# Half a unit of weights more ahead, a first gather in parts, another order of units, places compared out of PSUM, and eight idle products

**Profiler page.** One profiled execution on the slowest core, in us unless ns is written; L12 is line 12 of the kernel. 1 busy time (PEld: TensorE's weight loads), 2 busy tenths in 40 slices (PEclk: granted clock), 3 DMA queues, 4 the chain that ended last, 5 costly groups with the idle time before them and its releaser, 6 DMA issues.

```text
span 1112.9 us, 11976 instructions
## 1 busy us (share of the span) xinstructions
PE 963.0 (87%) x4728; PEld 489.6 (44%) x4728; DVE 408.7 (37%) x712; ACT 261.8 (24%) x637; POOL 157.1 (14%) x107
## 2 busy tenths in 40 slices
PE   8999999999999999999999999966575757575856
PEld 7644444447887447545444445413131313131312
DVE  6759888856622113253632303202010202020201
ACT  3594968414421012322211112000000000000000
POOL 0956776750000000000000000000000000000000
PEclk9999999999999999999999999988887889888788
DMA  9443242352244446543223678999999999999998
GB/s 357 181 151 141 87 152 102 124 189 88 77 151 151 151 151 232 198 160 130 80 114 144 256 319 320 429 425 426 426 428 429 426 430 425 429 428 426 429 427 336
DMA packets 29486, 292.87 MB, mean 263 GB/s; under 512 B 8448, under 2 KB 9344, under 8 KB 10624
## 3 DMA queue, kind: packets, MB, share of 16 engines
q1 hardware_dynamic: 28352, 292.19, 64.8%
q10 hardware_dynamic: 1088, 0.05, 0.1%
HBM read 291.18 MB, written 1.05 MB: 263 GB/s over the span
## 4 chain that ended last, share of the span: by engine, by line
PE 65%; DMA 32%; ACT 1%; DVE 1%; issue 1%; SPq 0%; DVEq 0%; ACTq 0%
DMA mem<-in_experts 32%; PE psum L308 16%; PE psum L313 11%; PE psum L320 11%; PE psum L327 8%; PE psum L1517 3%; PE psum L763 2%; PE psum L775 1%; PE psum L1835 1%; PE psum L1549 1%; PE psum L801 1%; PE psum L862 1%; PE psum L786 1%; PE psum L1534 1%; PE psum L850 1%; PE psum L1498 1%
## 5 line engine op out<-in xcount | busy, mean ns | idle before, releaser
L1517 PE MATMUL psum<-mem 128*32 128x512 f32 x1016 | 146.8, 708 | 85.2 <-DMA mem<-in_experts 84.4
L320 PE MATMUL psum<-mem,hT 128*128 128x512 f32 x288 | 126.8, 596 | 0.5 <-issue 0.5
L308 PE MATMUL psum<-mem,hT 128*128 128x512 f32 x288 | 126.0, 594 | 0.1
L1517 PEld LDWEIGHTS psum<-mem 128*32 128x32 f32 x1016 | 30.6, 119 | 183.8 <-DMA mem<-in_experts 121.0
L320 PEld LDWEIGHTS psum<-mem,hT 128*128 128x128 f32 x288 | 55.7, 196 | 65.8 <-issue 65.8
L308 PEld LDWEIGHTS psum<-mem,hT 128*128 128x128 f32 x288 | 54.1, 190 | 66.5 <-issue 66.4
L313 PE MATMUL psum<-mem 128*128 128x512 f32 x160 | 69.9, 593 | 0.6 <-ACT mem L1786 0.6
L1544 PE MATMUL psum<-mem 128*32 128x512 f32 x256 | 45.7, 853 | 19.6 <-DMA mem<-in_experts 16.9
L313 PE MATMUL psum<-mem,hT 128*128 128x512 f32 x128 | 58.8, 602 | 3.8 <-ACT mem L1786 3.8
L327 PE MATMUL psum<-hT,mem 128*128 128x256 f32 x256 | 57.6, 382 | 0.0
L308 PE MATMUL psum<-mem 128*128 128x512 f32 x128 | 55.3, 592 | 0.0
(11 more groups left out here) (366 smaller groups left out, 1279.5 us busy)
## 6 DMA issues: line engine op xcount, KB each, us to landing
mem<-in_experts SPq DMA_DIRECT2D x87, 2048.0 KB, 35.7
mem<-in_front SPq DMA_DIRECT2D x39, 2048.0 KB, 7.6
mem<-in_experts SPq DMA_DIRECT2D x17, 1024.0 KB, 34.1
mem<-in_front SPq DMA_DIRECT2D x2, 1024.0 KB, 10.4
xn<-in_xT SPq DMA_DIRECT2D x1, 1024.0 KB, 7.2
mem<-in_ssm_b SPq DMA_DIRECT2D x2, 512.0 KB, 12.6
mem<-in_ssm_c SPq DMA_DIRECT2D x2, 512.0 KB, 17.9
xres<-in_x SPq DMA_DIRECT2D x1, 1024.0 KB, 9.6
```

The costliest lines, as they stand in the source:

```text
L308: ins = pe.matmul(dst, lhs[:, k, P * i:P * i + P], w[:, k, c0:c0 + 512], start=(k == 0), stop=(k == nk - 1))
L320: ins = pe.matmul(dst, tokens[:, k, i], w[:, k, :], start=(k == 0), stop=(k == KD - 1))
L1517: ins = pe.matmul(banks[m // 4][32 * q:32 * q + 32, :], xgT[:, k, 32 * q:32 * q + 32], w[q][:, FF * kk:FF * kk + FF], start=(k == 0), stop ...
```

**Starting point.**

| what | value |
|---|---|
| time, median of 3 runs | 1114.55 us (1114.36 to 1116.03) |
| time of the profiled execution | 1114.65 us |
| its span in the trace | 1112.9 us |
| mean granted TensorE clock | 0.94 |
| busy: PE, DVE, ACT, POOL | 87%, 37%, 24%, 14% of the span |
| DMA | 292.87 MB, 263 GB/s over the span |
| chain that ended last | PE 65%, DMA 32% |

**Computes.**

```python
def hier_moe(xn, w_rg, b_rg, w_re, b_re, w1, w3, w2):
    g_logits = xt @ w_rg + b_rg
    g_sel = argmax(g_logits); g_w = max(softmax(g_logits))
    e_logits = (xt @ w_re + b_re).reshape(T, N_GROUPS, EXPERTS_PER_GROUP)
    e_in_group = e_logits of the chosen group
    top_v, top_i = lax.top_k(e_in_group, TOP_K)
    e_w = softmax(top_v) * g_w
    ...
    def run_block(tok, w, e):
        xb = x_pad[tok]
        hid = silu(xb @ w1[e]) * (xb @ w3[e])
        return (hid @ w2[e]) * w[:, None]
    ...
    # x = x + sum of the blocks' rows at their tokens
```

**Patch.**

- Half of unit 1 (two of its four experts) is loaded to two places outside the ring: 1,024 columns of `area`, once the last transposed sums are read, and 1,024 columns of the constants that hold the first block's masks. The left half of unit 11 takes the half of slot 0 so freed, ahead of use.
- The units of w1 and w3 are ordered by rows: w1 rows 0 to 3, w3 rows 0 to 3, then w1 and w3 rows 4 to 7 (in blocks of 128).
- The first gather goes to bank 2 for k = 0, 1 and bank 4 for k = 2, 3, with a copy for each; k = 4 to 7 are gathered after the third unit.
- The place is compared in PSUM: `upper` has 1024 subtracted on its diagonal, the slots are lowered by 1024, and the product with `aexp` is left out.
- Eight idle products in place of ten; the first half of the logits has its own signal; in each group the first sum goes between w2's units and the second between the halves of the last unit.

```diff
-    put("upper", p <= np.arange(P)[None, :])
+    put("slots", np.arange(1, 33) - PLACE0)
+    put("upper", (p <= np.arange(P)[None, :]) - PLACE0 * np.eye(P))
...
+        second_sides = [area[:, 12032:13056], con[:, CONST_AT["mask0"][0]:CONST_AT["mask0"][0] + 1024]]
...
         def load_ahead(sp, slot):
-            sp.dma_start(ring[:, slot, :], A["experts"][0, slot + 1]).then_inc(slot_loaded[slot], 16)
+            if slot:
+                sp.dma_start(ring[:, slot, :], A["experts"][0, slot + 1]).then_inc(slot_loaded[slot], 16)
+            else:
+                sp.dma_start(ring[:, 0, 2048:4096], A["experts"][0, 1, :, 2048:4096]).then_inc(slot_loaded[0], 16)
+                sp.dma_start(ring[:, 0, 0:2048], A["experts"][0, UNITS - 1, :, 0:2048]).then_inc(left_loaded, 16)
+
+        def load_second(sp, side):
+            sp.dma_start(second_sides[side], A["experts"][0, 1, :, 1024 * side:1024 * side + 1024]).then_inc(second_loaded, 16)
...
-                act.wait_ge(unit_used, it * UNITS + 4)
+                act.wait_ge(unit_used, it * UNITS + 6)
...
-            for n in range(10):
+            for n in range(8):
                 pe.matmul(banks[6][:, 0:256], ident, con[:, 0:256], start=True, stop=True)
...
                 def gather(ks):
                     for k in ks:
+                        bank = banks[2 if soon and k < 2 else 4 + k // 4]
                         for i in range(2):
-                            ins = pe.matmul(banks[4 + k // 4][:, P * (k % 4):P * (k % 4) + P], xn[:, i, P * k:P * k + P],
+                            ins = pe.matmul(bank[:, P * (k % 4):P * (k % 4) + P], xn[:, i, P * k:P * k + P],
                                             sel_[:, P * i:P * i + P], start=(i == 0), stop=(i == 1))
-                        if k % 4 == 3:
+                        if k % 4 == 3 or soon and k == 1:
                             ins.then_inc(gather_full, 1)
-                soon = first and it == 0
-                gather(range(6 if soon else KD))
-                pe.wait_ge(xg_low, it + 1)
+                gather(range(4 if soon else KD))
+                pe.wait_ge(xg_low, 1 if soon else it + 2)
                 for m in range(8):
-                    if m == 2:
-                        if soon:
-                            gather(range(6, KD))
+                    if soon and m == 1:
+                        pe.wait_ge(xg_low, 2)
+                    if soon and m == 3:
+                        pe.wait_ge(shifted, 3)
+                        gather(range(4, KD))
+                    if m == 4:
                         pe.wait_ge(xg_high, it + 1)
                     w = expert_unit(it, half, m)
                     for kk in range(2):
-                        k = 2 * (m % 4) + kk
+                        k = 4 * (m // 4) + 2 * (m % 2) + kk
...
-                pe.wait_ge(selT_ready, it + 1)
-                pe.wait_ge(y_low, it + 1)
-                for n in range(2):
-                    add_up(n)
+                    if m == 9:
+                        pe.wait_ge(selT_ready, it + 1)
+                        pe.wait_ge(y_low, it + 1)
+                        add_up(0)
                 for side, bank in enumerate((3, 1)):
+                    if side:
+                        add_up(1)
...
-            step(dve.tensor_tensor(place[:, :, 0:EXPERTS], aexp, banks[5][:, 0:64].rearrange("p (i n) -> p i n", i=2), ALU.mult))
+            counted = banks[5][:, 0:64].rearrange("p (i n) -> p i n", i=2)
...
-            select(slice(0, GROUP_OF)).then_inc(sel_ready, 1)
+            select(slice(0, GROUP_OF), counted).then_inc(sel_ready, 1)
+            dve.tensor_copy(place[:, :, 0:EXPERTS], counted).then_inc(shifted, 1)
+            dve.tensor_copy(first_place, counted).then_inc(shifted, 1)
...
-            take_gathered(0, 0, xg_low)
+            for n in range(2):
+                dve.wait_ge(gather_full, n + 1)
+                take(2 * n, 2, banks[2 + 2 * n], xg_low)
...
             sp.dma_start(eleventh, A["experts"][0, AHEAD - 1]).then_inc(eleventh_loaded, 16)
+            load_second(sp, 1)
...
                     load_first(sp, 1)
-            sp.wait_ge(logits_full, 1)
+                    tp.to_read(sp, TP_M2 + 3)
+                    load_second(sp, 0)
+            sp.wait_ge(logits_full, 2)
...
+            logits(1, 0).then_inc(logits_full, 1)
             logits(0, 1)
-            logits(1, 0)
             logits(1, 1).then_inc(logits_full, 1)
```

More of the change, by code:

```diff
@@ L34 @@
                 ("folds", 3), ("columns", 16), ("ssm_par", 96), ("norm_mix", 8),
-                ("none", 128), ("causal", 128), ("mask0", 512), ("mask1", 512), ("tri64", 64), ("upper", 128),
+                ("none", 128), ("causal", 128), ("mask0", 512), ("mask1", 512), ("tri64", 64), ("slots", 32), ("upper", 128),
                 ("chunk0", 256), ("cos2", 64), ("sin2", 64), ("rev4", 4), ("rev8", 8),
@@ L47 @@
 NCONST = _at
+PLACE0 = 1024
 NCONST1 = CONST_AT["none"][0]
@@ L233, in expert_units @@
     for m, name in enumerate(("w1_2", "w3_2")):
-        w = inputs[name][0].reshape(8, 4, 4, 2, P, 512)
-        units[:, 4 * m:4 * m + 4] = w.transpose(0, 2, 4, 1, 3, 5)
+        w = inputs[name][0].reshape(8, 4, 4, 2, P, 512).transpose(0, 2, 4, 1, 3, 5)
+        for half in range(2):
+            units[:, 4 * half + 2 * m:4 * half + 2 * m + 2] = w[:, 2 * half:2 * half + 2]
     w = inputs["w2_2"][0].reshape(8, 4, 2, 2, P, 2, 512)
@@ L343, in build @@
         tenth, eleventh = area[:, 13368:17464], area[:, 18432:22528]
+        second_sides = [area[:, 12032:13056], con[:, CONST_AT["mask0"][0]:CONST_AT["mask0"][0] + 1024]]
+        second_loaded = sem("second_loaded")
         first_loaded, tenth_loaded, eleventh_loaded = sem("first_loaded"), sem("tenth_loaded"), sem("eleventh_loaded")
@@ L347, in ring_slot, with load_expert_unit @@
             return (u - 3) % NSEM_RING if u >= AHEAD else u - 1
-        def load_expert_unit(sp, m, group, half=0):
+        def load_expert_unit(sp, m, group, half=0, ahead=False):
             s = (half * UNITS + m - 3) % NSEM_RING
@@ L353, in load_expert_unit @@
             if m == UNITS - 1:
-                sp.dma_start(ring[:, s, 0:2048], src[:, 0:2048]).then_inc(left_loaded, 16)
+                if not ahead:
+                    sp.dma_start(ring[:, s, 0:2048], src[:, 0:2048]).then_inc(left_loaded, 16)
                 sp.dma_start(ring[:, s, 2048:4096], src[:, 2048:4096]).then_inc(slot_loaded[s], 16)
@@ L1396, in sync_of_experts @@
                 sp.wait_ge(unit_used, m - (NSEM_RING + 1 if m < AHEAD + NSEM_RING else NSEM_RING - 1))
-                load_expert_unit(sp, m % UNITS, m // UNITS, m // UNITS)
+                load_expert_unit(sp, m % UNITS, m // UNITS, m // UNITS, ahead=(m == AHEAD))
             sp.wait_ge(sweeps_ready, 1)
@@ L1475, in unit_of_first_pair @@
                     return [sides[q // 2][:, q % 2] for q in range(GROUP_OF)]
+                if u == 1:
+                    pe.wait_ge(second_loaded, 32)
+                    pe.wait_ge(slot_loaded[0], 16 * (earlier_loads[0] + 1))
+                    return second_sides + [
+                        ring[:, 0, 1024 * q:1024 * q + 1024] for q in (2, 3)]
                 if u == AHEAD - 2:
@@ L1491, in group @@
                 if s is not None:
-                    pe.wait_ge(shifted, s + 2)
+                    pe.wait_ge(shifted, s + 4)
                 pe.wait_ge(sel_ready, it + 1)
+                soon = first and it == 0
                 def gather(ks):
                     for k in ks:
+                        bank = banks[2 if soon and k < 2 else 4 + k // 4]
                         for i in range(2):
-                            ins = pe.matmul(banks[4 + k // 4][:, P * (k % 4):P * (k % 4) + P], xn[:, i, P * k:P * k + P],
+                            ins = pe.matmul(bank[:, P * (k % 4):P * (k % 4) + P], xn[:, i, P * k:P * k + P],
                                             sel_[:, P * i:P * i + P], start=(i == 0), stop=(i == 1))
-                        if k % 4 == 3:
+                        if k % 4 == 3 or soon and k == 1:
                             ins.then_inc(gather_full, 1)
-                soon = first and it == 0
-                gather(range(6 if soon else KD))
-                pe.wait_ge(xg_low, it + 1)
+                gather(range(4 if soon else KD))
+                pe.wait_ge(xg_low, 1 if soon else it + 2)
                 for m in range(8):
-                    if m == 2:
-                        if soon:
-                            gather(range(6, KD))
+                    if soon and m == 1:
[4 more added lines that the diff above has]
+                    if m == 4:
                         pe.wait_ge(xg_high, it + 1)
@@ L1514, in group @@
                     for kk in range(2):
-                        k = 2 * (m % 4) + kk
+                        k = 4 * (m // 4) + 2 * (m % 2) + kk
                         for q in range(GROUP_OF):
```

(30 more changed lines are left out.)

**Outcome.** Run time stayed within half a per cent, down by 0.31%.

| | before | after |
|---|---|---|
| median of runs side by side (us) | 1114.95 (8 runs, 1113.51 to 1118.96) | 1111.9 (8 runs, 1110.45 to 1112.85) |
| ratio, 95% interval | | 0.9969, 0.9956 to 0.9983 |
| profiled execution (us), its span | 1114.65, 1112.9 | 1112.25, 1110.5 |
| mean granted clock | 0.94 | 0.939 |

The kernel became faster by 3.5 us by the ratio (1.9 to 4.9); 4.55 had been forecast. The median of 1111.9 lies 0.2 above the stated range, the ratio applied to 1114.55 gives 1111.1, inside it.

What follows compares the result with a forecast made beforehand. From the restart of the weight stream on, DMA was taken to bound the kernel at 427 GB/s. Terms 2.45 + 2.0 + 0.1 = 4.55 us took 1114.55 to 1110.0 us, range 1108.7 to 1111.7.

Steps and rivals of the forecast that it cites:

- The main cause, the bytes: Weight stream after the restart: 1 MB more loaded ahead leaves 1.05 MB less at 427 GB/s, 2.45 us.
- The two new loads: Load queue ahead of the restart: both loads fall in stretches where the queue has room.
- The restart, 2.0 us: Load waiting for unit 1: issued earlier by 0.85 (idle products), 0.25 (PSUM compare), about 0.9 (first gather); together 2.0 us.
- 0.85 us for leaving two out: Idle products before the place products: eight at about 0.43 us each instead of ten start the place products 0.85 us earlier.
- the earlier first half of the logits: Logits before the place products: its gain is hidden behind the products, so nothing was counted.
- The sums at the end, 0.1 us: End of the kernel: the reordered sums were counted as a gain of 0.1 us.
- The way to slower: Gather and first two units: low clock doubles their 2 + 3.6 us, 5.6 lost, 1115.6 us; slower given 0.03.

**Why the prediction came out 1 us too large.**

The kernel became 3.5 us faster (1.9 to 4.9) where 4.55 had been forecast: 2.45 for 1 MB less to load, 2.0 for an earlier restart of the loads, 0.1 for the sums at the end. A unit is 2 MB of expert weights; the restart is the first load that has to wait until a unit has been used.

**The main cause, the bytes: right.** The kernel is bound by one stream of weights at 427 GB/s from about 686 us until the last half unit lands (1104.6 us), and 1 MB (half a unit) more ahead means 2.45 us less after the restart. From the moment at which the stream runs fully to the end it was 426.00 us before and 423.44 after, 2.56 less. With the half unit undone and all else kept the kernel took 0.9991 of the time before (0.9982 to 1.0) instead of 0.9969: 2.5 of the 3.5 us. But the half unit brings this only together with the rest of the change, as told below: alone it gained nothing. The two new loads cost nothing that could be seen where they were put: a load ahead of this stretch was issued at 652.13 before and at 651.61 to 652.61 in the five executions that had both new loads and the new path; with the half unit alone it was 652.99, in one execution.

**The restart, 2.0 us: right for one state of the clock, mis-sized for the others.** The prediction read the path to the restart from one execution, in which the granted clock was at 0.50 (the 1.2 GHz level) while the ten idle products ran, and booked 0.85 us for leaving two out. Compared with an execution of the changed kernel that has the low clock in the same place, the path is 2.05 us shorter (31.03 instead of 33.08). But that stretch moves from execution to execution of the same program: in the changed kernel it lay once between 678 and 682 us, once between 670 and 674. At full clock ten products end 0.33 us before they are in the way, and ten instead of eight gave 0.9967 against 0.9968. With the clock full in both, the change takes 1.4 us off the path (its old side read from the kernel before with the half unit alone added): 0.21 up to the small products that count each token's place in its expert (4.90 us after the first idle product instead of 5.11), 0.26 from them to the gather (1.53 instead of 1.79), 0.93 from the gather's start to unit 0 (1.95 instead of 2.88). The 0.21 is the earlier first half of the logits, which the prediction had put at nothing as hidden behind the idle products: after the last product of the logits VectorE's first step takes 0.25 us, for one half, instead of 0.55 for both. In whole paths, from the load at about 652 us to the restart: 30.82 to 31.03 us with the new gather at full clock, 32.26 to 32.43 with it at the low one; the old path with the low clock in the gather was 33.77, about 1.4 longer than the new one in the same case.

The Trainium skill, page "TensorE: Matmul & The Clock Gate", section "What's actually happening", says that the activity window behind this clock runs freely and is not reset when a kernel starts, and that the place of a change therefore varies, there by 0.5 us either way. The traces agree that it varies between executions, but by far more: the same instructions had the low stretch about 8 us apart in two executions. That the free window is the reason no run here shows.

**The gap behind a smaller first load: missed.** Before, the restart issued 2 MB at once and the next load followed 3.8 us later, in time. With half of it gone ahead, 1 MB is left, through in 2.45 us, and the next load waits for the third unit. In the changed kernel, where the third unit stands ahead of the rest of the gather, it is issued 1.7 us after the first, and still the stream starts worse: it lost 2.2 to 2.3 us after the issue in three of four executions (1.8 in the fourth), against 1.6 to 1.7 with the whole unit. That is about 0.5 us off the expected 4.55. Why it still does when the next load comes in time is not shown. With a later next load it is worse: with the second part of the gather put back ahead of the third unit the next load came 3.8 us after the first and the loss was 3.0 us, and with the half unit put alone into the kernel before it was 3.0 too, and that kernel gained nothing (1.0001, 0.9992 to 1.0011). Half a unit ahead and a third unit that follows at once belong together; the new order of the units allows this, as its first four need only what the first gather brings.

**The sums at the end, 0.1 us: probably too small, and its size stays open.** At full clock the order of the sums changes nothing, since the last half unit lands at about the time at which TensorE gets to it; from the landing of unit 10 to the end it is 10.7 us either way. But TensorE waits for weights all through this part, and the low clock sometimes takes its last units: then, with the old order, unit 10's products took 3.6 us instead of 2.0 and the end came 12.2 us after the landing. Such a late end stands in two of three traces with the old order and in one of five with the new; these are too few to price it. With the old order of the sums back the changed kernel took 0.9982 (0.9974 to 0.9991), 1.4 us more than the 0.9969 of the change, though the intervals overlap. The parts do not quite add up: 2.45 for the bytes, 1.4 for the path, less 0.5 for the gap, is 3.35, which leaves the sums little of the measured 3.5.

**The way to slower: half true.** The prediction feared the low clock in gather and first two units, 5.6 us. It came into the gather, and in two of them into the first products of unit 0 too, in three of the six executions traced with the new path and made that path 1.2 to 1.6 us longer, not 5.6; in the other three it lay in the idle products or came not at all. With it the kernel is still faster. That leaving out two idle products brings it there is not shown: it lay in the old gather too, behind ten of them, when the half unit alone was added.

**What stays open.** The half unit alone should have left 2.45 less 1.3 us and left nothing; its one trace, of the slowest of its eleven runs, had the late end besides, and whether that is frequent enough was not measured. The pieces of the shorter path are read from traces; apart from the idle products none of them was undone by itself. Nor was it tried to keep the clock up through the wait for the weights at the end.

**What to carry to other kernels.**

When a stream of loads sets the end, a place more ahead is worth its bytes at the stream's rate, but only if the load after the restart can still be issued before the now smaller first one is through: look at what that next load waits for and move it ahead too (with both done the start of the stream still cost 0.5 us more here). Before a path is priced from one trace, look whether the granted clock was low in it; terms that exist only at one level of the clock (here two idle products, 0.85 us) may be worth nothing in the next execution, so cost both cases. Work that waits for the last weights should be placed so that it has slack at the low clock, not only at the full one.

**What the runs showed of the hardware.**

- The granted clock fell to 0.50 although TensorE had been busy without a break (in the kernel before 2.00 of 2.00 us in each stretch from 664 to 674 us), shortly behind 32 matmuls of 36 columns; and it stayed at 1.00 in an execution in which TensorE stood idle for 1.20 us (the one with the old sums). Between 668 and 684 us it was low once in six of the eight executions, at different places, and in two not at all, though the same matmuls stood ahead of it each time.
- Right after the restart the 16 DMA engines showed shares of 0.88 to 0.96 at 311 to 360 GB/s in the changed kernel (689 to 692 us), against 1.01 at 427 in the steady stream. What lowers the rate there no run isolates.
